# Two-layer hybrid encoder trunk on eight cores: weight loads, squares and one projection of the first stretch in another order

**Profile.** One profiled execution on the slowest core, in us unless ns is written; L12 is line 12 of the kernel. 1 busy time (PEld: TensorE's weight loads), 2 busy tenths in 40 slices (PEclk: granted clock), 3 DMA queues, 4 the chain that ended last, 5 costly groups with the idle time before them and its releaser, 6 DMA issues.

```text
span 1331.9 us, 18784 instructions; the slowest of 8 cores (1328.3 to 1331.9 us)
## 1 busy us (share of the span) xinstructions
PE 1301.6 (98%) x6452; PEld 601.4 (45%) x6452; DVE 583.2 (44%) x806; ACT 503.4 (38%) x779; POOL 227.7 (17%) x509
## 2 busy tenths in 40 slices
PE   6899999999999999999999999999999999999997
PEld 2444444444444444444444444444444444444443
DVE  5888545666553355223472345323363222121122
ACT  5898456887542242221252242221152111111111
POOL 3323222000221130011131131011021112000000
PEclk9999999999999999999999999999999999999999
DMA  9897499444875459527487629826287619962032
GB/s 186 160 175 141 133 197 174 80 73 78 220 192 131 127 114 172 94 48 129 102 233 146 164 76 165 142 36 113 74 213 167 171 67 173 173 113 48 20 108 95
DMA packets 52079, 173.94 MB, mean 131 GB/s; under 512 B 6033, under 2 KB 6161, under 8 KB 51730
## 3 DMA queue, kind: packets, MB, share of 16 engines
q0 software_dynamic: 30672, 97.14, 46.4%
q1 hardware_dynamic: 21168, 75.54, 16.2%
q10 hardware_dynamic: 146, 0.05, 0.0%
HBM read 236.28 MB, written 33.55 MB: 203 GB/s over the span
## 4 chain that ended last, share of the span: by engine, by line
PE 90%; DVE 4%; issue 2%; DMA 2%; ACT 1%; POOL 1%; DVEq 0%; POOLq 0%; ACTq 0%; SPq 0%
PE psum L948 43%; PE psum L1019 23%; PE psum L957 11%; PE psum L1007 8%; PE psum L987 2%; PE psum L1029 2%; DMA wring<-e_in 1%; DVE A L1318 1%; DVE psum L1212 1%; DMA XN<-x 0%; DVE A L1287 0%; DVE WORKB L1246 0%; PE psum L997 0%; DVE WORK L1235 0%; POOL wring L1415 0%
## 5 line engine op out<-in xcount | busy, mean ns | idle before, releaser
L948 PE MATMUL psum<-XN,wring 128*128 128x512 bf16 x2816 | 632.2, 379 | 3.9 <-DVE WORK L1235 1.9
L948 PEld LDWEIGHTS psum<-XN,wring 128*128 128x128 bf16 x2816 | 273.5, 98 | 329.1 <-issue 6.8
L1019 PE MATMUL psum<-wring,A 128*128 128x512 bf16 x1408 | 307.3, 379 | 0.0
L1252 DVE TENSOR_TENSOR A<-A,psum 128x512 bf16<-128x512 bf16 x176 | 120.3, 686 | 300.5 <-PE psum L948 298.7
L1078 ACT ACTIVATE A<-psum 128x512 bf16<-128x512 f32 x176 | 105.0, 598 | 372.5 <-PE psum L948 367.0
L957 PE MATMUL psum<-XN,wring 128*128 128x512 bf16 x896 | 209.1, 383 | 5.5 <-DMA wring<-e_in 3.9
L1019 PEld LDWEIGHTS psum<-wring,A 128*128 128x128 bf16 x1408 | 137.1, 98 | 162.1
L1212 DVE TENSOR_TENSOR psum<-psum,GAIN 128x1024 f32<-128x1024 f32 x63 | 77.6, 1232 | 263.5 <-ACT WORKB L1051 263.5
L1051 ACT ACTIVATE WORKB<-psum 128x1024 bf16<-128x1024 f32 x63 | 64.5, 1024 | 322.6 <-PE psum L1019 245.4
L1391 POOL TENSOR_SCALAR STAT<-STAT 128x1 f32<-128x1 f32 x143 | 29.9, 209 | 675.3 <-ACT WORKB L1051 509.6
L957 PEld LDWEIGHTS psum<-XN,wring 128*128 128x128 bf16 x896 | 86.3, 98 | 110.9 <-issue 11.8
(11 more groups left out here) (128 smaller groups left out, 636.1 us busy)
## 6 DMA issues: line engine op xcount, KB each, us to landing
wring<-w_gu POOLq DMA_DIRECT2D x88, 512.0 KB, 17.0
WORK<-hbuf SPq DMA_DIRECT2D x48, 512.0 KB, 5.5
hbuf<-WORK SPq DMA_DIRECT2D x44, 512.0 KB, 6.0
wring<-w_dn POOLq DMA_DIRECT2D x44, 512.0 KB, 7.9
wring<-e_in POOLq DMA_DIRECT2D x40, 256.0 KB, 13.9
WORK<-x SPq DMA_DIRECT2D x20, 512.0 KB, 8.4
wring<-w_outs POOLq DMA_DIRECT2D x20, 512.0 KB, 5.4
out<-WORK SPq DMA_DIRECT2D x15, 512.0 KB, 2.9
```

The costliest lines, as they stand in the source:

```text
L948: ins = e.matmul(ps(s.bank), lhsT=W[:, c, s.up * P:(s.up + 1) * P], rhs=XN[s.half][:, c, toks(s.tile)], start=(c == 0), stop=(c == KC - 1))
L1019: ins = e.matmul(ps(it.pair + q), lhsT=A[:, it.b // 4, c, blk(it.b % 4)], rhs=W[:, c % 2, q * NT:(q + 1) * NT], start=(c == 0), stop=(c == ...
L1252: e.tensor_tensor(out=a, in0=a, in1=ps(s.bank), op=ALU.mult).then_inc(sems["up"], 1)
```

**Starting point.**

| | us |
|---|---|
| median of 3 runs | 1334.23 |
| the profiled execution's own time | 1333.44 |
| its span, slowest core | 1331.9 |
| its cores | 1328.3 to 1331.9 |
| TensorE busy in the span | 1301.6 (98%) |
| VectorE busy | 583.2 (44%) |
| ScalarE busy | 503.4 (38%) |
| GpSimd busy | 227.7 (17%) |

**Computes.**

```python
def rms_norm(x, g):
    xf = x.astype(jnp.float32)
    y = xf * lax.rsqrt(jnp.mean(xf * xf, axis=-1, keepdims=True) + RMS_EPS)
    return y.astype(x.dtype) * g

def even_mixer(h, w_in, conv_w, conv_b, w_r, b_r, w_i, b_i, lam, sc_conv_w, w_out):
    z = h @ w_in
    xa, ga, bg, cg, hs = jnp.split(z, [...], axis=-1)       # five maps of 512 columns each
    xa = causal_dwconv(xa, conv_w) + conv_b
    ya = rg_lru(xa, w_r, b_r, w_i, b_i, lam) * jax.nn.gelu(ga)
    yb = bg * causal_dwconv(cg * hs, sc_conv_w)
    return jnp.concatenate([ya, yb], axis=-1) @ w_out

def reference(x, ...):
    h = x
    for layer in range(DEPTH):                               # DEPTH = 2; layer 1 uses odd_mixer
        hn = rms_norm(h, norm_mix_pre[layer])
        m = even_mixer(hn, ...) if layer % 2 == 0 else odd_mixer(hn, ...)
        h = h + rms_norm(m, norm_mix_post[layer])
        f = swiglu(rms_norm(h, norm_ffn_pre[layer]), w_gate[layer], w_up[layer], w_down[layer])
        h = h + rms_norm(f, norm_ffn_post[layer])
    return h
```

**Change tried.** Weight unit 0 is issued ahead of block 1's statistic, when block 1's x has landed; units 1 and 2 behind that statistic; unit 3 behind the statistic of block 3. In the head, block 3's pre1 now stands ahead of block 0's evict, and the first part of the constants' setup behind block 3's pre2. In FIRST_PART, units 10 to 13 are issued behind the statistic of block 4, units 14 to 16 behind that of block 5, and 17 to 20 behind that of block 7; `bg0` stands behind `gt0`, and `xa2` behind `ri1`. The two pause steps, which no engine executes, are gone. No work is added or taken away.

```diff
--- before.py
+++ after.py
@@ -40,9 +40,9 @@
 ALONE = 8
 
 FIRST_PART = """
-wt4 wt5 xa0 wt6 xa1 cg0 xt0 bg0 xt1 cv0 xb0 Hw0 Hw1 cc0 hs0 wt7 wt8 wt9 Ns0 ri0 cv1 xb1 gt0 xa2 ex0 Hw2 pp0
-ri1 xt2 hs1 Ns1 Hw3 wt10 gt1 sc0 ix0 Nx0 cg1 ex1 Nt0 cv2 ix1 Ns2 wt11 xa3 cc1 Nx1 Ns3 wt12 ga0 wt13 pp1 wt14
-Nx2 wt15 Nt1 wt16 sq0 wt17 xb2 wt18 bg1 wt19 Nx3 wt20 Ne0 wt21 cg2 wt22 Ne1 wt23 Nt2 wt24 sq1 wt25 ri2 Nt3 ga1
+wt4 wt5 xa0 wt6 xa1 cg0 xt0 xt1 cv0 xb0 Hw0 Hw1 cc0 hs0 wt7 wt8 wt9 Ns0 wt10 wt11 wt12 wt13 ri0 cv1 xb1 gt0
+bg0 ex0 Hw2 pp0 ri1 xa2 xt2 hs1 Ns1 wt14 wt15 wt16 Hw3 gt1 sc0 ix0 Nx0 cg1 ex1 Nt0 cv2 ix1 Ns2 xa3 cc1 Nx1 Ns3
+wt17 wt18 wt19 wt20 ga0 pp1 Nx2 Nt1 sq0 xb2 bg1 Nx3 Ne0 wt21 cg2 wt22 Ne1 wt23 Nt2 wt24 sq1 wt25 ri2 Nt3 ga1
 xt3 sn0 hs2 ge0 Ne2 cg3 gt2 sc1 cv3 ge1 Ne3 cc2 xb3 sn1 xa4 xt4 ix2 pp2 Gn0 bg2 ri3 cc3 bg3 sc2 hs3 xa5 wt26
 ex2 ga2 ga3 gt3 ex3 cv4 cg4 yl0 pp3 Hl4 xt5 sq2 Bk0 xb4 sq3 sc3 ix3 ri4 ge2 xa6 cc4 yl1 sn2 ge3 gt4 cv5 sn3
 xt6 Hl5 yl2 xb5 hs4 ex4 yl3 bg4 ix4 pp4 Po4 cg5 Ps4 wt27 sc4 wt28 sq4 ri5 xa7 Pm4 Ph4 Po5 sn4 gt5 ga4 cc5 Hl6
@@ -137,7 +137,8 @@
         self.normed_over = ()
         self.gain = [None] * 4
         self.gain_xn = [0] * 4
-        self.weights_from = []
+        self.weights_from = 0
+        self.weights_hold = {}
         self.build()
         self.place_weights()
 
@@ -261,17 +262,17 @@
             if i in self.weights_here:
                 at = self.weights_here[i]
                 assert ready <= at <= self.first_use[u], (i, self.units[u], ready, at, self.first_use[u])
-                slots.setdefault(at, []).append(Step(kind="weights", unit=u, tag=self.units[u][0], after=after))
+                slots.setdefault(at, []).append(Step(kind="weights", unit=u, tag=self.units[u][0], after=after,
+                                                     hold=self.weights_hold.get(i, ())))
             else:
-                wanted.append((max(ready, self.weights_from[min(i // 2, 2)]), self.first_use[u], u, after))
+                wanted.append((max(ready, self.weights_from), self.first_use[u], u, after))
         at = -1
         for ready, first, u, after in sorted(wanted):
             at = max(at + 1, ready)
-            if at > self.weights_from[2]:
-                stats = ("pre1", "post1", "sp_sq")
-                at = max([at] + [k + 1 for k in range(at, min(at + BEHIND, first - BEHIND)) if self.steps[k].kind in stats])
+            stats = ("pre1", "post1", "sp_sq")
+            at = max([at] + [k + 1 for k in range(at, min(at + BEHIND, first - BEHIND)) if self.steps[k].kind in stats])
             assert at <= first, (self.units[u], at, first)
-            slots.setdefault(at, []).append(Step(kind="weights", unit=u, tag=self.units[u][0], after=after))
+            slots.setdefault(at, []).append(Step(kind="weights", unit=u, tag=self.units[u][0], after=after, hold=()))
         self.loads_at = slots
         out = []
         for i, s in enumerate(self.steps):
@@ -289,33 +290,32 @@
         self.gain[PRE_MIX] = 0
         for it in head:
             self.hload(it)
+        self.weights_here = {}
+        self.weights_hold = {0: (head[1].loaded,)}
         self.pre1(head[0])
         self.pre2(head[0])
+        self.weights_here[0] = len(self.steps)
         self.pre1(head[1])
-        self.weights_from.append(len(self.steps))
-        self.add("pause")
-        self.add("pause")
+        self.weights_here[1] = self.weights_here[2] = len(self.steps)
         self.pre2(head[1])
         self.pre1(head[2])
         self.turned(head[0])
+        self.pre2(head[2])
+        self.pre1(head[3])
+        self.weights_here[3] = len(self.steps)
         self.evicted(head[0])
-        self.pre2(head[2])
-        self.weights_from.append(len(self.steps))
-        self.add("pause")
-        self.add("pause")
-        self.pre1(head[3])
-        self.add("setup", part=0)
         self.turned(head[1])
         self.evicted(head[1])
         self.pre2(head[3])
+        self.add("setup", part=0)
         self.turned(head[2])
         self.evicted(head[2])
         self.turned(head[3])
         self.evicted(head[3])
         self.add("setup", part=1)
         self.add("setup", part=2)
-        self.weights_from.append(len(self.steps))
         self.add("wri")
+        self.weights_from = len(self.steps)
         self.first_part(FIRST_PART.split())
         self.banks_for_mixing()
         first = [(hc, 0) for hc in range(EARLY)]
@@ -361,7 +361,6 @@
     def first_part(self, words):
 
         self.ein = {}
-        self.weights_here = {}
         units = [Step(half=0, j=i % 4, t=i // 4, fresh=i < 4, room=HIGH if i >= 4 else MIXER) for i in range(8)]
         items = [self.item("n", 0, 0, b) for b in range(4, NB)] + [self.item("o", 0, 0, b) for b in range(4)]
         unit = {"xa": self.lru_xa, "xt": self.lru_tap, "cv": self.lru_conv, "xb": self.lru_xcb, "ri": self.lru_ri,
@@ -1398,6 +1397,7 @@
             for s in steps:
                 k = s.kind
                 if k == "weights":
+                    pool.wait_through(s.hold)
                     pool.wait_ge("pe", s.after)
                     what, u = s.tag[0], s.unit
                     if what == "gu":
```

**Forecast.** Bound: what the first 131 us can give, as TensorE alone with unchanged work follows. Head 1.3 plus stretch 2.6 makes 3.9 us, so 1334.2 becomes 1330.3 us, between 1327.3 and 1333.6; chance 0.98 within 2%.

**Effect.** Run time stayed within half a per cent, down by 0.14%.

The changed kernel takes 1332.31 us in the median of 23 runs; the kernel before, run beside it, takes 1334.69 us. The ratio of the two is 0.9986 with a 95% interval of 0.9980 to 0.9992: faster by 1.1 to 2.7 us, about 1.9. (The medians are over all 23 runs; two of them after and five before took 1355 us or more, as happens when some cores are granted a lower clock, and the ratio is taken without these.)

A forecast was written before the change was run, and what follows sets the result against it.

The forecast's parts named there:

- both terms: Head, 1.3 us off the path, and stretch from 30 to 62 us, 2.6 us; together 3.9 us.
- Only the first 131 us can change: Whole kernel: the change acts only in the first 131 of 1331.9 us; behind that TensorE alone, same work.
- The head gives 1.3 us: Head: block 3's VectorE step starts where the constants' arithmetic did, 13.89 instead of 15.15 us, 1.3 us off the path.
- 2.6 us of the 5.6 us of waits come through: Stretch 30 to 62 us: of TensorE's 1.7 and 3.9 us waits, 2.6 us gained, the rest becomes waits for VectorE.
- VectorE sets the pace up to 131 us: From the 30 to 62 us stretch on: VectorE nearly full, 16.62 us busy of 20, using earlier work only in gaps.
- The way to a slower end: Norm steps: seven 256 KB loads delay x and GpSimd, 3 us of stalls, about 1336 us; over 2% slower: chance 0.01.
- The rival: The slower end: loads among the norm steps, about 1336 us; no chance of its own, over 2% slower 0.01.

**Why the prediction was half right: the direction held, both terms were too large.**

**The main cause.** The kernel is 1.9 us faster (ratio 0.9986, 0.9980 to 0.9992) because in the first 130 us TensorE no longer stands still for late input weights and for the PSUM bank of bg, and VectorE is therefore fed sooner: its 2.7 us of waits for TensorE ahead of L1306, on the slowest core, are gone. From the first input projection to the feed-forward matmuls the eight cores took 111.0 us on average before and 109.7 after. With only the new order of that stretch, behind the old head, it took 109.4 us; with only the new head 110.8. (The times of these two kernels can't be told from that of the kernel before: ratios 0.9993, 0.9984 to 1.0002, and 0.9998, 0.9989 to 1.0007. The split rests on the traces of eight cores each.) The gain ends at 1.3 us because the stretch then waits for VectorE's fixed order: TensorE's wait for VectorE at the output projection grew from 0.5 to 1.7 us on cores that were late before, and two cores of the kernel before had that wait of 1.7 us already, with the shortest stretch, 109.8 us. With 3.4 us of VectorE's work left out of the changed kernel (most columns of two convolution taps, in four units) that wait was gone on all cores and the stretch took 107.9 us.

**Only the first 131 us can change.** The prediction said so, and it nearly held: from the first feed-forward matmuls that wait for VectorE, near 130 us, to the end the kernel before took 1200.1 us on average and the changed one 1200.5 us.

**The head gives 1.3 us: wrong in size.** The step was that block 3's VectorE work would start where the constants' arithmetic had started, since GpSimd has no loads ahead of block 3's statistic. The first projection started 0.3 us sooner on average (19.12 to 18.82 us), and 0.4 us sooner with the new head alone (18.70); over the five kernels with the whole new head it started at 18.63 us, over the two with the old one at 19.01. GpSimd did begin the statistic sooner, by 1.0 us on core 4. But it now meets VectorE's 1.28 us step of block 2. On six of the eight cores the second of its two operations began inside that step, took 1.33 to 1.44 us instead of 0.56 and ended 0.41 or 0.42 us behind it. The path went from the constants to GpSimd; the term had put GpSimd at nothing. This agrees with the Trainium skill, SBUF — State Buffer, section "Who interferes with whom": a VectorE instruction with two SBUF inputs contends with a GpSimd instruction that reads SBUF, and the one that comes second waits for the whole of the other. The traces agree: VectorE's step reads x and the gain, both in SBUF, and keeps its 1.28 us, while GpSimd's operation, which began second, ends behind it; on the two cores where it began after VectorE's step it took 0.55 us. So the traces show that the overlap costs the time; that a shared port is the reason is read, not shown by a run.

**2.6 us of the 5.6 us of waits come through: wrong in size on average.** The 5.6 us were 1.7 us for bg's bank and 3.9 us for late input weights. The mechanism was right: most of the waits go (bg's wholly, those for weights from 1.9 to 1.0 us on average), and part of them turns into waits for VectorE (0.8 to 1.7 us on average at the output projection). But 1.3 us came through, averaged over the cores. The 5.6 us were read on the slowest core alone, whose weights came latest: 3.9 us of waits for them, where the mean of the eight cores was 1.9. On that slowest core the stretch took 112.8 us, and the slowest core of the changed kernel has 109.7, which is 3.1 us less; it lost 1.4 us of that again at the start (20.22 instead of 18.86 us), as x of block 2 reached it late. And the two parts of the 5.6 us don't add: with bg put back to its old place the stretch took 109.9 us, with the loads put back 110.0 us, against 111.0 us before and 109.7 with both changed. That VectorE sets the pace up to 131 us held only in part: of the 3.4 us left out of its work 1.8 came through.

**The way to a slower end: not seen.** The rival was that seven loads among the norm steps would hold GpSimd and compete with x. In the stretch where they stand no such cost was found: with them and the old head it took 109.4 us. The early load of the first weight unit does not delay x either: ScalarE began to square block 2 at 9.7 to 10.0 us on average in the five kernels with it, and at 10.0 us in the kernel that issued it later. There the first projection started at 19.14 us, 0.3 us later than in the changed kernel.

**What was left out: 0.3 us given back behind 130 us.** From 131 to 260 us TensorE waits for VectorE's step of the second half's norms. Before, seven cores of eight wait 0.5 us there and one 1.1; after, four of eight wait 0.9 to 1.3 us. Up to 2.7 us was seen on one core of the kernel with less VectorE work, and behind it ScalarE waits for x of the second half. This is that core from 131 to 260 us:

```profile
ACT WORKB L1067 <- DMA WORK<-x: 5.8, 4, 2.3
PE psum L1028 <- DVE WORKB L1245: 2.7, 3, 1.5
```

With the new head alone all eight cores stayed at 0.5 us, so it goes with the new order of the stretch. It was larger in other kernels with that order or a part of it: the time from 130 us to the end was 1200.5 to 1201.2 us on average in five of them, against 1200.1 before, so 0.4 to 1.0 us of what the stretch gains can be lost there. Whether the cores, which now reach this place closer together, hold up one another's x loads was not tried, and stays open.

**What to carry to other kernels.**

When a wait is taken off one engine's path, compare the stretch on all cores: a core that happens to have little of the wait already shows about what the change can reach, here 109.8 us against a mean of 111.0, where 109.7 was measured. Waits of one engine on one path don't add up: earlier weights alone and bg's new place alone gave some 1.0 us each, both gave 1.3. And before a small operation of GpSimd is moved earlier, look at what VectorE runs at its new place.

**What the runs showed of the hardware that was not expected.**

- GpSimd's one-column operation L1394 takes 0.56 us alone and up to 1.44 us when it begins inside VectorE's 128x1024 step; it then ends 0.41 or 0.42 us behind that step, wherever inside it began (0.25 to 0.37 us after its start). On the slowest core after, the operation ahead of it, L1390, took 1.16 us in the same way and ended 0.06 us behind VectorE's step, where it takes 0.19 otherwise. VectorE's step kept its 1.28 us. In the kernel with less VectorE work L1395, the same operation, began 0.06 us after such a step on one core, took 1.65 us and ended 0.43 us behind it.
- Transfers arrive unevenly between the cores of one execution: ScalarE began block 2's squares between 9.54 and 11.92 us, and TensorE's waits for the same weights were 0.6 us on one core and 3.9 us on another of the kernel before.
